# Eight-core gMLP and attention trunk: a rebuilt order of attention, start, weight halves and last columns

### What does this kernel compute?

```python
# layer 0: gated mixing over chunks of 128 tokens
u, v = split(gelu(rms_norm(x, g) @ w_in))          # 1024 -> 2 x 1024
x = x + (u * (tril(w_s) @ rms_norm(v, g_v) + b_s)) @ w_out
x = x + conv_ffn(x)
k, v = split(rms_norm(x, g_kv) @ w_kv); k = rms_norm(k, g_k)   # 4 heads of 64, shared
# layer 1: attention in a window of 128, 16 heads, sinks, ALiBi
q = rms_norm(rms_norm(x, g) @ w_q, g_q)
p = softmax_with_sink(q @ k.T / 8 + bias)
x = x + (p @ v) @ w_o
x = x + conv_ffn(x)
# conv_ffn(x): gate, up = split(causal_conv3(rms_norm(x, g) @ w_in)); (silu(gate) * up) @ w_out, width 2816
```

### What does the change do?

The order of work, in seven parts: (1) the eight pairs of attention are woven into the query, value and output products, keys and values being split into two products and heads paired so that both halves of a pair use keys where they lie, and softmax takes its sink as a column of its logits; inverse roots there start from ScalarE's logarithm and exponential and one refinement. (2) VectorE makes every `w_lo`; GpSimd makes none. (3) The last 4 tokens of the mixing are computed elementwise on VectorE. (4) The first product works on six groups together, and its loads come in another order. (5) 14 matmuls on constants run first. (6) Layer 1's ConvFFN takes 131 columns where it took 132, and the first down product 258 where it took 260. (7) The down product's and output's banks and the places of the norms change with it.

```diff
+W2 = W1 - 1
+F0 = 2
...
-    product(V0, KT, KT, 4)
+    product(V0, KT, KT, 6)
     product(U0, KT, KT, 0)
     product(A0, KT, KT, 4)
     product(FU0, 2 * FT, KT, 4)
     product(FD0, KT, FT, 2)
-    product(KV0, 4, KT, 4)
+    product(K0, 2, KT, 2)
     product(QG0, PAIRS, KT, 0)
-    product(O0, KT, KT, 4)
+    product(VV0, 2, KT, 0)
+    product(O0, KT, KT, KT)
...
-
-ON_POOL = [c in (4, 6) or c >= FIRST_TILE[FU0] // PER and c % 4 == 1 for c in range(SPLIT)]
-LOWER_COUNT = [sum(p == ON_POOL[c] for p in ON_POOL[:c + 1]) for c in range(SPLIT)]
...
+def pieces_of(c):
+
+    if 1 <= c <= HALVED:
+        return (0, PER // 2), (PER // 2, PER)
+    return ((0 if c else PER // 2, PER),)
...
-            sp.dma_start(par[:, 0:COL_CONV], params[:, 0:COL_CONV]).then_inc(par_landed, 16)
+            def load_x(n):
+                a, b = X_PARTS[n]
+                sp.dma_start(xT[:, a:b, :], x_t[:, (a - 1) * W:(b - 1) * W].rearrange("p (k t) -> p k t", k=b - a)
+                             ).then_inc(x_landed[n], 16)
+
+            for n, (a, b) in enumerate(FIRST):
+                sp.dma_start(w_raw[:, 0, a * P:b * P], w_stream[0][:, a * P:b * P]).then_inc(first_landed[n], 16)
             half = PER * P // 2
-            for k in range(KT):
-                sp.dma_start(xT[:, k, :], x_t[k * P:(k + 1) * P, :]).then_inc(x_landed[k], 16)
-                if k == 0:
-                    sp.dma_start(w_raw[:, 0, 0:half], w_stream[0][:, 0:half]).then_inc(first_landed, 16)
-                if k == 1:
-                    sp.dma_start(w_raw[:, 0, half:], w_stream[0][:, half:]).then_inc(landed[0], 16)
-                if k and k % 2 == 0:
-                    load(k // 2)
+            sp.dma_start(w_raw[:, 0, half:], w_stream[0][:, half:]).then_inc(landed[0], 16)
+            for c in range(1, 4):
+                load(c)
+                load_x(c + 1)
+            for c in range(4, 10):
+                load(c)
             sp.dma_start(ws[:, :, :].rearrange("p g t -> p (g t)"), w_s).then_inc(ws_landed, 16)
             sp.dma_start(bs[:, :, :].rearrange("p g t -> p (g t)"),
                          b_s.rearrange("(a n) -> a n", a=1).broadcast_to([P, D])).then_inc(bs_landed, 16)
-            load(4)
-            sp.dma_start(par[:, COL_CONV:], params[:, COL_CONV:]).then_inc(conv_landed, 16)
+            for c in range(10, RING):
+                load(c)
...
-            split = [0]
-
-            def split_to(n):
-
-                for c in range(split[0], min(n, SPLIT)):
-                    if ON_POOL[c]:
-                        pool.wait_ge(hi_done, c + 1)
-                        s = c % RING
-                        nc.gpsimd.tensor_tensor(w_lo[:, s, :], w_raw[:, s, :], w_hi[:, s, :].bitcast(F32),
-                                                ALU.subtract).then_inc(lower_pool, 1)
...
-            split_to(7)
+            add_squares(1, W)
...
-            add_squares(1, W)
-            pool.wait_ge(ws_scaled, 1)
-            nc.gpsimd.tensor_scalar(wsr[:, 1, :, :], ws[:, :, :], small[:, 0, 1:2], None, ALU.mult).then_inc(ws_scaled, 1)
-            add_squares(2, W, A0)
...
+                if g >= 2:
+                    pool.wait_ge(y_ready, g - 1)
+                nc.gpsimd.tensor_copy(sbuf[:, g % 2, 2 * P:W], y_last[:, g, :]).then_inc(tail_put, 1)
...
+            def seed(nth, r, mean, tmp):
+
+                n = SEED_AFTER.index(nth) + 1
+                act.wait_ge(sums_read, nth)
+                nc.scalar.activation(tmp, mean, ACT.Ln).then_inc(log_done, 1)
+                act.wait_ge(log_done, n)
+                nc.scalar.activation(r, tmp, ACT.Exp, scale=-0.5).then_inc(seed_done, 1)
...
 
                 link(nc.vector.tensor_tensor(tmp, root, root, ALU.mult))
                 link(nc.vector.scalar_tensor_tensor(out=tmp, in0=tmp, scalar=-0.5, in1=mean,
                                                     op0=ALU.mult, op1=ALU.mult))
-                link(nc.vector.scalar_tensor_tensor(out=r, in0=tmp, scalar=1.5, in1=root,
-                                                    op0=ALU.add, op1=ALU.mult))
-
...
+            def small_rsqrt(r, sums, mean, tmp, scale, eps, nth, signal=None):
+
+                means(mean, sums, scale, eps)
                 dve.wait_ge(sums_read, nth)
                 link(nc.vector.tensor_scalar(tmp.bitcast(I32), mean.bitcast(I32), 1, None, ALU.logical_shift_right))
                 link(nc.vector.tensor_scalar(r.bitcast(I32), tmp.bitcast(I32), -1.0, float(MAGIC), ALU.mult, ALU.add))
-                for _ in range(3):
-                    refine(r, r, mean, tmp)
-
-            def norm(n, blocks, chunks=0):
+                for n in range(3):
+                    refine(r, r, mean, tmp, signal if n == 2 else None)
+
+            def seeded(r, mean, tmp, nth, signal=None):
+
+                dve.wait_ge(seed_done, SEED_AFTER.index(nth) + 1)
+                refine(r, r, mean, tmp, signal)
+
...
+            def mix_last():
+
+                dve.wait_ge(last_read, 1)
+                dve.wait_ge(v_last_done, KT)
+                link(nc.vector.tensor_tensor(vw_last[:, :, :, :], w_last[:, :, :, :],
+                                             v_last[:, :, :].unsqueeze(2).broadcast_to([P, KT, 4, 4]), ALU.mult))
+                link(nc.vector.tensor_reduce(y_last[:, :, :], vw_last[:, :, :, :], AX_X, ALU.add))
+                link(nc.vector.tensor_tensor(y_last[:, :, :], y_last[:, :, :],
+                                             par[:, COL_AV:COL_AV + KT].unsqueeze(2).broadcast_to([P, KT, 4]), ALU.mult))
+                nc.vector.tensor_tensor(y_last[:, :, :], y_last[:, :, :], bs[:, :, 0:4],
+                                        ALU.add).then_inc(last_mixed, 1)
...
                                                           op0=ALU.mult, op1=ALU.add)
                 last.then_inc(lg_free, 1)
                 dve.wait_ge(lg_free, i + 1)
-                link(nc.vector.tensor_reduce(small[:, 7, c], lg[:, i % 4, :, :], AX_X, ALU.max))
-                link(nc.vector.scalar_tensor_tensor(out=small[:, 3, c], in0=small[:, 7, c], scalar=-1.0,
-                                                    in1=small[:, 1, c], op0=ALU.mult, op1=ALU.min))
-                nc.vector.tensor_tensor(small[:, 4, c], small[:, 3, c], par[:, COL_SINK + 2 * i:COL_SINK + 2 * i + 2],
-                                        ALU.add).then_inc(max_done, 1)
...
             def denominators(i):
                 dve.wait_ge(exp_done, i + 1)
                 c = slice(2 * i, 2 * i + 2)
-                link(nc.vector.tensor_tensor(small[:, 7, c], small[:, 5, c], small[:, 6, c], ALU.add))
-                nc.vector.reciprocal(small[:, 8, c], small[:, 7, c]).then_inc(den_done, 1)
...
-            for i in range(PAIRS):
-                queries(i)
-                if i:
-                    lower_q(i - 1)
-                if i == 2:
-                    key_factors()
-                if i == 4:
-                    keys()
-                if i == 5:
-                    query_roots(0)
-            lower_q(PAIRS - 1)
...
+            queries(0)
+            key_roots()
+            lower_q(0)
+            queries(1)
+            keys()
+            lower_q(1)
+            lower_k(0)
+            lower_k(1)
+            query_means(0)
+            queries(2)
+            query_roots(0)
+            masked(0)
+            lower_q(2)
+            queries(3)
+            masked(1)
+            denominators(0)
+            lower_q(3)
+            queries(4)
+            query_means(1)
+            lower_q(4)
+            denominators(1)
...
+            lower_q(7)
+            denominators(4)
+            query_means(2)
+            query_roots(2)
+            masked(5)
+            scaled_by_token(VV0, vr[:, 0, :])
+            last_tokens()
+            denominators(5)
+            masked(6)
+            tail_denominators()
+            denominators(6)
+            scaled_by_token(VV0 + 1, vr[:, 1, :])
+            masked(7)
+            denominators(7)
             add_out(O0, late, lambda dt: None)
...
-                    nc.tensor.matmul(banks[:, 6 + g % 2, n * P:(n + 1) * P], v_tok[:, n, f], wsr[:, n, g, :],
-                                     start=True, stop=True)
-                nc.tensor.matmul(banks[:, 6 + g % 2, 2 * P:W], v_tail[0:4, f], wsr_t[0:4, g, :], start=True,
-                                 stop=True).then_inc(mix_full, 1)
+                    mm = nc.tensor.matmul(banks[:, 6 + g % 2, n * P:(n + 1) * P], v_tok[:, n, f], wsr[:, n, g, :],
+                                          start=True, stop=True)
+                mm.then_inc(mix_full, 1)
...
+            for _ in range(14):
+                nc.tensor.matmul(banks[:, 7, 0:P], ones[:, :], ones[:, :], start=True, stop=True)
 
             need(consts, 2)
-            norm(0, 0, V0 + 3, W, 0, PER)
+            norm(0, 0, V0 + 5, W, -14, 8)
             for j in range(KT):
-                after(V0 + j + 5)
-                if j == 5:
```

(231 more changed lines are left out.)

694 lines of the change are left out of this document (391 added, 303 removed).

### What does the profiler show before the change?

How to read it: one execution, slowest core, us unless ns; L and a number is a source line. 1 busy time by engine, 2 the same in 40 slices (tenths; PEclk the granted TensorE clock), 3 DMA queues, 4 the chain that set the end, 5 groups by cost and what they waited for, 6 DMA issues and landing times.

```text
span 518.3 us, 9810 instructions; the slowest of 8 cores (514.5 to 518.3 us)
## 1 busy us (share of the span) xinstructions
PE 479.6 (93%) x3912; PEld 465.7 (90%) x3912; DVE 327.6 (63%) x703; ACT 192.5 (37%) x392; POOL 186.4 (36%) x203
## 2 busy tenths in 40 slices
PE   3799999999999999997999999976899999999998
PEld 3798899999999999997899999864689999999998
DVE  3646878658999999999977611669501575655000
ACT  5457636723444444444366623335523010000000
POOL 2552302324565555566444330363302242332000
PEclk9979999999999999999999999886779999999999
DMA  7998435655555554543546566460037899899940
GB/s 202 274 343 272 161 87 157 180 187 168 174 168 173 168 169 163 164 163 123 195 130 184 183 186 185 161 182 1 1 113 242 283 271 303 283 305 293 282 133 17
DMA packets 28989, 96.24 MB, mean 186 GB/s; under 512 B 3344, under 2 KB 6032, under 8 KB 28944
## 3 DMA queue, kind: packets, MB, share of 16 engines
q1 hardware_dynamic: 28656, 95.36, 59.0%
q10 hardware_dynamic: 288, 0.27, 0.2%
HBM read 94.80 MB, written 0.54 MB: 184 GB/s over the span
## 4 chain that ended last, share of the span: by engine, by line
PE 60%; DVE 25%; issue 5%; ACT 4%; DMA 3%; SPq 2%; POOL 1%; ACTq 0%
PE banks L1097 29%; PE banks L1093 9%; PE banks L1094 8%; PE banks L1095 8%; DVE tb L874 6%; DVE w_lo L733 6%; DVE ab L883 5%; DMA w_raw<-w_stream 3%; DVE zb L896 2%; ACT w_hi L490 2%; DVE c_lo L889 2%; DVE lg L953 1%; DVE small L959 1%; PE banks L1146 1%; SPq L351 1%
## 5 line engine op out<-in xcount | busy, mean ns | idle before, releaser
L1093 PE MATMUL banks<-h_hi,w_hi 128*128 128x260 f32 x512 | 150.8, 295 | 18.7 <-DVE w_lo L783 8.6
L1094 PE MATMUL banks<-h_lo,w_hi 128*128 128x260 f32 x512 | 146.7, 286 | 0.0
L1095 PE MATMUL banks<-h_hi,w_lo 128*128 128x260 f32 x512 | 146.1, 285 | 0.0
L426 POOL TENSOR_SCALAR tb<-zb,par 128x260 f32<-128x260 f32 (+1 forms) x88 | 77.6, 882 | 123.0 <-DVE zb L896 111.1
L733 DVE TENSOR_TENSOR w_lo<-w_raw,w_hi 128x1024 fp32r<-128x1024 f32 (+1 forms) x74 | 99.6, 1362 | 30.2 <-ACT w_hi L490 30.2
L1093 PEld LDWEIGHTS banks<-h_hi,w_hi 128*128 128x128 f32 x512 | 98.3, 192 | 22.7 <-issue 15.6
L1095 PEld LDWEIGHTS banks<-h_hi,w_lo 128*128 128x128 f32 x512 | 98.5, 192 | 0.0
L1094 PEld LDWEIGHTS banks<-h_lo,w_hi 128*128 128x128 f32 x512 | 98.3, 192 | 0.1
L1097 PE MATMUL banks<-hq,w_raw 128*128 128x132 f32 x832 | 97.7, 279 | 0.1
L1097 PEld LDWEIGHTS banks<-hq,w_raw 128*128 128x128 f32 x832 | 96.1, 192 | 0.4 <-issue 0.3
L490 ACT ACTIVATE w_hi<-w_raw 128x1024 fp32r<-128x1024 f32 (+1 forms) x94 | 93.6, 1041 | 7.2 <-DMA w_raw<-w_stream 7.1
(11 more groups left out here) (158 smaller groups left out, 585.2 us busy)
## 6 DMA issues: line engine op xcount, KB each, us to landing
w_raw<-w_stream SPq DMA_DIRECT2D x175, 512.0 KB, 4.4
xT<-x_t SPq DMA_DIRECT2D x8, 130.0 KB, 6.9
out_t<-xT SPq DMA_DIRECT2D x8, 66.0 KB, 3.5
w_raw<-w_stream SPq DMA_DIRECT2D x2, 256.0 KB, 5.7
ws<-w_s SPq DMA_DIRECT2D x1, 512.0 KB, 9.7
bs<-b_s SPq DMA_DIRECT2D x1, 512.0 KB, 11.9
kx<-kx ACTq DMA_DIRECT2D x2, 130.0 KB, 4.8
par<-params SPq DMA_DIRECT2D x1, 176.0 KB, 13.1
```

The source lines that it names most:

```text
L426: nc.gpsimd.tensor_scalar(tb[:, j % 4, 0:width], zb[:, j % 3, 2:2 + width], par[:, c + 2 * 2 * FT:c + 2 * 2 * FT + 1], par[:, c + 3 * 2 * ...
L1093: nc.tensor.matmul(to, hi, m_hi, start=first, stop=False)
L1094: nc.tensor.matmul(to, hi, m_lo, start=False, stop=False)
L1095: mm = nc.tensor.matmul(to, lo, m_hi, start=False, stop=last)
```

### How fast was the old version?

| what | value |
|---|---|
| time, median of 3 runs | 520.64 us (519.67 to 556.56) |
| profiled execution, slowest core, its span | 518.3 us |
| TensorE matmuls busy | 479.6 us, 93% |
| VectorE busy | 327.6 us, 63% |
| ScalarE busy | 192.5 us, 37% |
| GpSimd busy | 186.4 us, 36% |
| read from HBM | 94.8 MB, 184 GB/s over the span |
| chain that ended last | TensorE 60%, VectorE 25%, issue 5%, ScalarE 4%, DMA 3% |

### What was expected?

TensorE, busy for 480 of 518 us, was taken to set the pace through empty time, slow clock and lost work. Terms -21 - 9 - 4 - 1.3 + 4 = -31 took 520.6 to 489 us, range 477 to 503.

### Did it help?

Run time went down by 8.6%.

The changed kernel takes 475.62 us, the median of 4 runs (474.82 to 476.77), where the kernel before takes 520.61 us beside it. The ratio is 0.9136, with a 95% interval of 0.9114 to 0.9158: 45 us, or 8.6%, less. (One run of the kernel before, of 556.56 us, was disturbed and is left out of the ratio.)

What follows compares the result with a forecast made beforehand.

Steps and rivals of the forecast that it cites:

- weight halves: First ConvFFN: GpSimd's halves move to VectorE, three more in 39 us (3.5 us), 2.5 won back; costs about 4 us.
- The strongest rival: First ConvFFN: VectorE limits at 3.6 us a group, 20 us more, woven chain stalls TensorE 10; 520 us; within 2%: 0.05.
- Attention: Attention after the last query product: weaving its matmuls between query, value and output products returns 21 of 34.4 us.
- Start and mixing: Kernel start: six groups per x tile and earlier first weights return 9 us; mixing tail about 4 us; together -13.
- the mixing tail: Mixing: a product and a transpose go of each two tiles; with small slots in attention's tail, about 4 us.
- Narrower products: ConvFFN: 528 tiles lose one column of 132, saving 0.9 us; the first down product saves 0.4 us.
- The term for one column: ConvFFN: one column fewer of 132 in 528 tiles, from 2 x 0.111 us each, saves 0.9 us.

### Why was the prediction wrong?

The main cause of the 45 us is that TensorE lost its gaps in three stretches: attention (17.0 us), the first ConvFFN (16.2 us) and the start with the mixing (12.6 us). In attention and at the start its slow clock went too; in the first ConvFFN the clock was 1.00 before and after. The forecast of 489 us foresaw the first and the last; it missed 475.6 us because of the ConvFFN.

**The failed step: weight halves.** The prediction said that VectorE, busy for 94% of the first ConvFFN, would gain three halves in 39 us, win back 2.5 us from less contention, and cost 4 us in all. Measured, the first ConvFFN became 16.2 us shorter. The step was wrong in its sign, for two reasons, and each edit made alone in the kernel before shows one.

- Part of VectorE's 94% was waiting for GpSimd. A product of 0.41 us took up to 2.48 us beside a GpSimd half of 2.4 us, because it waited for the whole of that half. In the 39 us that the prediction looked at (169 to 208 us), three of six such products were slow, which is 6.1 us of waiting where it credited 2.5 us; the three halves that it took over cost it some 3.9 us (1.3 each). Moving the halves to VectorE, which adds work to it, took 7.4 us off (514.4 us beside 521.8).
- The rest of the stretch was partly another wait. VectorE's list asked for its half at the step at which ScalarE's list came to make the upper half, so it waited for it (9.8 us from 100 to 262 us). One piece later in VectorE's list, with the halves where they were, took 10.7 us off (511.0 us). This edit is part of the full change, as `split_goal(g) - 1` for `split_goal(g)`, but is not in the lines of the diff shown above, and it was not priced at all.

Both together in the kernel before took 17.5 us off (504.3 us), about what the stage gained in the changed kernel. In the changed kernel itself, each edit taken back alone cost less: 2.2 us for the halves, which is within the noise, and 5.2 us for the goal; both taken back together was not run. VectorE's way from its first to its last `c_lo` (the lower half of the down product's input) went from 130.3 to 115.9 us, the same with both edits in the kernel before and in the changed one. TensorE's own pace, some 0.12 us a matmul and 8 x 3 matmuls a group, is 2.9 us a group or 127 us for 44 (estimates from the trace's starts), and the up products take 128.2 us now. So VectorE was the limit of this stage before, when TensorE waited 10.0 us for it, and TensorE is after, when it has no wait. The prediction did price the contention, but from the mean of VectorE's halves (1.29 against 1.10 us); the loss lay in another instruction, the product.

**The strongest rival**, VectorE becoming the limit at 3.6 us a group, never came: it runs at 2.76 us a group (115.9 us for 21 pairs of groups) where it ran at 3.10, because the waits for GpSimd and for ScalarE are gone.

**Attention: -21 forecast, -17.0 measured.** The direction and the place held. TensorE was idle for 11.3 us between 308 and 396 us before, and is for 2.8 us between 282 and 351 us after; the rest is mostly the clock, which stood at 0.67 to 0.87 over 57 us of it before and falls to 0.86 and 0.97 for 10 us each after. These are windows of the kernel before (length, busy us of PE, PEld, DVE, ACT and POOL, clock, DMA share, GB/s):

```profile
330.00:343.00 13.00, 13.00 (x100) 12.30 (x98) 10.04 (x41) 3.78 (x12) 6.42 (x20) 0.87 0.54 157
343.00:353.00 10.00, 4.50 (x38) 3.75 (x38) 6.80 (x18) 4.22 (x16) 6.06 (x13) 0.70 0.34 104
353.00:363.00 10.00, 7.63 (x52) 5.21 (x53) 9.10 (x37) 5.04 (x20) 3.12 (x3) 0.67 0.00 1
363.00:377.00 14.00, 11.44 (x89) 9.09 (x87) 6.34 (x25) 6.89 (x29) 4.75 (x5) 0.74 0.00 1
377.00:387.00 10.00, 10.00 (x77) 9.03 (x76) 0.00 (x0) 1.70 (x6) 0.00 (x0) 0.79 0.34 104
```

The term that was too large is the 21 us for attention. The prediction took the attention products for 18 us busy at the reduced clock, or 13 us at the full one. The three windows from 343 to 377 us have 23.6 us busy at 0.67 to 0.74, which is some 17 us at full clock (an estimate from these rows), and 34 less 17 leaves the 17 us that were measured. The reason given was not enough: I wrote only of weaving. With the inverse roots made the long way on VectorE again, in the woven order, the changed kernel took 483.8 us, 8.2 us more, and in the trace this stage grew by 8.6 us. So a chain of VectorE that is shorter by 9 us of small operations is worth nearly what it holds, even though matmuls lie between its links. About half of the 17 us thus hangs on the short roots. What the weaving is worth by itself in the old order was not measured, nor what the sink as a column of the logits is.

**Start and mixing: -13 forecast, -12.6 measured.** Before, TensorE was busy for 26.7 of the first 39 us, at clock 0.74 in the last third; after, for 35.3 us at 1.00, of which the 14 constant products are 5.9 us, so 29.4 us are work. The first real product starts at 6.7 for 8.6 us. The sum came out, though part of the 4 us for the mixing tail was meant for attention; which of load order, six groups, warm-up and tail made it stays open, since none was run alone, so the agreement may be luck. The mixing's tail products (16 matmuls, 3.0 us busy, overlapping) are gone from the trace.

**Narrower products: -1.3 forecast.** The 352 matmuls of the last product run from 476.20 to 515.01 us with 132 columns and from 430.42 to 469.23 us with 131 (the start of the last block of seven): 38.81 us both times. The term for one column was nothing. Why 131 costs what 132 does stays open: TensorE has no gap in either, and DMA had a share of 0.98 in the up products. For two columns of 260 in the first down product 0.4 us was forecast; it took 63.4 us with 260 columns in the kernel before with both edits, and 63.1 us in the changed kernel, which fits but is not that edit alone.

Sum: -12.6 - 16.2 - 17.0 + 0.2 = -45.6 us of span (518.3 to 472.7), against a forecast of -31; 20 us of error in the first ConvFFN, and some 5 us the other way elsewhere, most of it in attention.

### What carries over to other kernels?

A busy share near one doesn't say that an engine is full of work: it may hold waits for another engine. Compare the minimum and the maximum duration of the same instruction, and look at what the other engine does at the maxima, before judging that it can't take more. Where two engines walk through the same list in order, try letting the consumer ask one item later than the producer makes it; here one `- 1` was worth 10.7 us in one kernel and 5.2 us in the other. And before crediting an interleaved order with hiding a dependent chain, lengthen the chain alone: here 9 us of small operations came back as 8 us of time.

### What did the runs show of the hardware?

- VectorE's product of two SBUF operands waited for whole instructions of GpSimd: it took 0.41 us at least and 2.48 us at most beside GpSimd's halves of 2.4 us, and never over 0.43 us once GpSimd made no halves in this stage. GpSimd's one-input tap varies too: in the changed kernel with VectorE's goal set back it took 0.73 us at 167.9 us and 2.04 us at 171.0 us, the latter beside a half that VectorE made. That VectorE held it up is argued from this meeting, not tested.

```profile
167.92 0.73 POOL L488 TENSOR_SCALAR tb<-zb,par 128x260 f32<-128x260 f32 x1 [1.11 <-DVE zb L1061]
170.99 2.04 POOL L488 TENSOR_SCALAR tb<-zb,par 128x260 f32<-128x260 f32 x1 [2.34 <-DVE zb L1061]
```

```profile
171.54 1.22 DVE L851 TENSOR_TENSOR w_lo<-w_raw,w_hi 128x1024 fp32r<-128x1024 f32 x1
```

- TensorE's granted clock in the kernel before was 0.63 in the window of attention in which it was busy for 9.2 of 13 us, and still 0.79 from 377 to 387 us, at the start of the output product, in which it had no gap. Gaps didn't always go with a slow clock: in the first ConvFFN it was busy for 9.99 of 13 us (234 to 247 us) at 1.00, and from 330 to 343 us it was busy throughout at 0.87. The level between is a mean over time at 1.2 and at 2.4 GHz.
- Products of 131 and of 132 columns in full float32 had the same pace, 38.81 us over the same number.
